# Plain fp32 matmuls with stationary weights cut into four column tiles of 32 weight columns, in a hybrid S5 and attention layer

## The edit

Each plain matmul of a 128x128 weight block becomes four, one for each 32 weight columns; each writes its own 32 partitions of the same PSUM columns. Operands, sums and the order of parts are as before, and so is the one signal per part.

```diff
+TC = 32
...
-                ins = mm(ps[:, bank_of(name), OWN * tile:OWN * tile + OWN], raw[i % RAWS][:, P * m:P * m + P], a[:, kt],
-                         start=kt == 0, stop=kt == last - 1)
+                for c in range(0, P, TC):
+                    ins = mm(ps[c:c + TC, bank_of(name), OWN * tile:OWN * tile + OWN],
+                             raw[i % RAWS][:, P * m + c:P * m + c + TC], a[:, kt], start=kt == 0, stop=kt == last - 1)
                 if m == 7:
                     ins.then_inc(w_used, 1)
```

## The program it belongs to

```python
def _mixer_inputs(x, norm_gain, w_in, q_gain, k_gain):
    h = _rmsnorm(x, norm_gain) @ w_in
    u, z_a, q, k, v, z_b, g_a, g_b = jnp.split(h, SPLITS, axis=-1)
...
def _merge(x, y_ssm, z_a, o_attn, z_b, g_a, g_b, w_glu, b_glu, w_out_a, w_out_b, w_o):
    g = jax.nn.gelu(y_ssm, approximate=False)
    br_a = g * jax.nn.sigmoid(g @ w_glu + b_glu) * jax.nn.silu(z_a)
    br_b = o_attn * jax.nn.silu(z_b)
    mixed = jax.nn.sigmoid(g_a) * (br_a @ w_out_a) + jax.nn.sigmoid(g_b) * (br_b @ w_out_b)
    return x + mixed @ w_o
```

## Baseline

| | before |
|---|---|
| median of 3 runs | 485.8 us |
| profiled execution | 484.92 us, span of its slowest core 482.9 us |
| spans of the cores | 473.2 to 482.9 us |
| mean granted TensorE clock | 0.970 to 0.990 of full speed |
| PE (matmul) busy | 452.0 us (94%), 3520 records |
| PEld (weight load) busy | 390.4 us (81%), 3520 records |
| DVE / ACT / POOL busy | 318.4 / 221.1 / 25.6 us |
| DMA | 121.95 MB, mean 253 GB/s |

### One profiled run, no edit

The page is one execution under the profiler, slowest core; times in us unless marked ns, Lnnn a source line. Parts: engine busy times, 40 slices in busy tenths (PEclk is TensorE's granted clock), DMA queues, the critical chain, the costliest instruction groups (busy, mean ns, idle before and its releaser), DMA issues.

```text
span 482.9 us, 8632 instructions; the slowest of 8 cores (473.2 to 482.9 us)
## 1 busy us (share of the span) xinstructions
PE 452.0 (94%) x3520; PEld 390.4 (81%) x3520; DVE 318.4 (66%) x599; ACT 221.1 (46%) x317; POOL 25.6 (5%) x47
## 2 busy tenths in 40 slices
PE   0899999999999979999999899999998997999994
PEld 0899889999898968979897568888697885688873
DVE  4899499433599758952754479989794449854441
ACT  4994143422375224631656673277333536533330
POOL 1110000000001100000001030000000000000000
PEclk9999599999999989999999899999998998999997
DMA  8997999995986988759756988899986997999980
GB/s 220 318 319 154 240 266 290 263 268 163 270 259 171 249 187 234 249 149 269 234 180 183 238 291 276 245 311 325 289 265 196 321 312 240 326 320 339 321 324 27
DMA packets 41895, 121.95 MB, mean 253 GB/s; under 512 B 12720, under 2 KB 13040, under 8 KB 41728
## 3 DMA queue, kind: packets, MB, share of 16 engines
q1 hardware_dynamic: 39376, 113.62, 78.6%
q0 software_dynamic: 2480, 7.78, 6.2%
HBM read 117.36 MB, written 4.01 MB: 251 GB/s over the span
## 4 chain that ended last, share of the span: by engine, by line
PE 82%; DMA 9%; ACT 3%; DVE 2%; issue 2%; SPq 0%; POOL 0%; ACTq 0%
PE ps L507 26%; PE ps L540 25%; PE ps L432 21%; DMA raw<-in_wts 7%; PE ps L570 3%; DMA x_rawB<-in_xB 2%; PE ps L621 2%; PE ps L582 2%; DVE w_lo L1006 1%; ACT w_hi L760 1%; PE ps L692 1%; ACT S L851 1%; PE ps L701 1%; PE ps L636 0%; PE ps L678 0%
## 5 line engine op out<-in xcount | busy, mean ns | idle before, releaser
L760 ACT ACTIVATE w_hi<-raw 128x1024 fp32r<-128x1024 f32 x124 | 130.8, 1057 | 209.2 <-DMA raw<-in_wts 192.6
L1006 DVE TENSOR_TENSOR w_lo<-raw,w_hi 128x1024 fp32r<-128x1024 f32 x124 | 150.6, 1223 | 106.1 <-ACT w_hi L760 104.6
L540 PEld LDWEIGHTS ps<-x_own,raw 128*128 128x128 f32 x768 | 93.3, 193 | 5.6 <-issue 0.3
L540 PE MATMUL ps<-x_own,raw 128*128 128x80 f32 x768 | 92.0, 273 | 0.0
L507 PE MATMUL ps<-w_hi,x_hiB 128*80 128x512 f32 x128 | 54.4, 425 | 0.2 <-DVE w_lo L1006 0.2
L507 PE MATMUL ps<-w_lo,x_hiB 128*80 128x512 f32 x128 | 51.4, 402 | 0.0
L507 PE MATMUL ps<-w_hi,x_loB 128*80 128x512 f32 x128 | 51.4, 402 | 0.0
L432 PE MATMUL ps<-x_hiB,w_hi 128*128 128x264 f32 x128 | 37.3, 291 | 13.7 <-DVE w_lo L1006 13.7
L432 PE MATMUL ps<-x_hiA,w_hi 128*128 128x264 f32 x128 | 37.3, 292 | 0.0
L432 PE MATMUL ps<-x_loB,w_hi 128*128 128x264 f32 x128 | 37.0, 289 | 0.0
L432 PE MATMUL ps<-x_hiB,w_lo 128*128 128x264 f32 x128 | 37.0, 289 | 0.0
(11 more groups left out here) (346 smaller groups left out, 686.6 us busy)
## 6 DMA issues: line engine op xcount, KB each, us to landing
raw<-in_wts SPq DMA_DIRECT2D x204, 512.0 KB, 6.6
x_rawB<-in_xB SPq DMA_DIRECT2D x4, 528.0 KB, 13.7
x_rawA<-in_xA SPq DMA_DIRECT2D x4, 528.0 KB, 14.2
u_scr<-ev POOLq DMA_DIRECT2D x8, 264.0 KB, 5.6
ub<-u_scr SPq DMA_DIRECT2D x32, 66.0 KB, 5.8
f_scr<-fsb POOLq DMA_DIRECT2D x1, 1024.0 KB, 12.7
cst<-in_c_in POOLq DMA_DIRECT2D x1, 1024.0 KB, 9.3
bias<-f_scr POOLq DMA_DIRECT2D x2, 384.0 KB, 11.0
```

The lines of the kernel that those rows point to most:

```text
L540: ins = mm(ps[:, bank_of(name), OWN * tile:OWN * tile + OWN], raw[i % RAWS][:, P * m:P * m + P], a[:, kt], start=kt == 0, stop=kt == last - 1)
L760: A(w_hi[k % HIS][:], raw[i % RAWS][:], ACT.Copy).then_inc(w_hi_done, 1)
L1006: v.tensor_tensor(w_lo[i % RAWS][:], raw[i % RAWS][:], w_hi[NTH[i] % HIS][:].bitcast(F32), ALU.subtract).then_inc(w_split, 1)
```

## Forecast, written ahead of the run

TensorE was taken to bound the kernel (82% of the chain), weight DMA close behind; of 41 us some 13 arrive, plus about 1 from a shorter last part: 485.8 - 14 = 472 us, range 459 to 491.

## Measured

Change in run time: +1.6%.

The kernel with four column tiles took 492.56 us (median of 4 runs, 489.98 to 493.4) against 484.92 us (4 runs, 483.81 to 486.04): a ratio of 1.0156, with an interval of 1.0101 to 1.0212. It is slower by some 1.6%; 472 us was forecast.

The account below looks back on a forecast made before the run.

Parts of the forecast that it names:

- supply of instructions: Across the kernel, 7,680 more instructions fetched beside a saturated DMA, where issue waits of up to 2.88 us stand already.
- Cost of a plain part: Each plain part, 64 records at L701's 19.2 ns: 1.23 us, 0.51 us less than 1.74 us.
- The saving in full: TensorE time over 80 plain parts at 0.51 us less each: 41 us, not all of which arrives.
- What the weight DMA lets through: Weight DMA passes half of 16 us before 260 us, quarter to third of 16 to 420, none after: some 13 us.
- slower side: Plain parts at L621's 34 ns a record: 2.16 us, 0.42 more; 80 give about 515 us; slower 0.19.
- the pace of a full queue: At L701, 127 records ran at 19.2 ns behind 12.66 us of slow records, perhaps only with a full instruction queue.

## Looking back

### Why the forecast of a gain was wrong

The forecast was 472 us, 14 us less, from 485.8. It came out at 492.56, beside 484.92 for the kernel before. The step that failed is the supply of instructions, which the sum put at nothing; the lower clock, which was not in the forecast at all, did the rest.

**Cost of a plain part: right.** It was priced at 19.2 ns a record from the one place that already used 32-column tiles, 1.23 us a part in place of 1.74. Measured: 1.24 us.

**The saving in full: too large.** 80 parts x 0.51 us gave 41 us. But a split part that follows a tiled part takes 1.55 us, where it took 1.39, so a pair saves 0.35 us and not 0.51: 72 pairs and 8 plain parts by themselves make 29 us. With two tiles of 64 columns, where TensorE hardly starves, its busy time fell by 30 us, from 452.0 to 422.2.

**What the weight DMA lets through: the sum right, in part by luck.** Counted was that 14 of 41 us arrive. With two tiles of 64 columns, at the same cost a part, the kernel took 468.41 us against 481.94, 13.5 us less, in the one execution in which no core's clock was low, and its chain moved to the weight transfers, from 7% to 16%; on another chip two such executions were 13 to 14 us faster. So 13.5 us of 30 arrived, a larger share of a smaller saving. The places fit: the last u matmul ended 8.8 us earlier (243.7 against 252.5 us, average of eight cores), where 8 us had been counted, and 6.1 us came behind it, where 5 to 6 had been; the two profiles are of different chips, which is worth some 3 us.

**Supply of instructions: the step that failed.** It was named as the strongest way to the slower side, and the forecast said itself that the 127 records at 19.2 ns might show the pace of a full queue; yet it stood at nothing in the sum. Those 127 records and their weight loads are one block of 256 instructions behind 12.66 us of slow records. When every plain part is cut so, 128 records and their weight loads ran in 2.42 us and the next block came 2.0 to 2.1 us later: 4.5 us for 128 records, 35 ns each. This is the main cause of the measured outcome. TensorE waited 14.4 to 27.0 us on issue, 1.4 to 2.9 before, and with half the tiles, which takes fewer instructions (32 records a part, not 64) at the same TensorE time, 5.6 to 6.6. On the chip where all three forms ran, the cores at normal clock took 475.1 us before, 464.9 with two tiles and 479.0 with four. With four tiles only in the last 48 plain parts the kernel was 1.85% slower (1.0144 to 1.0226), while in four of five executions no core's clock was low.

The slower side had been priced at 34 ns a record, which turned out to be the pace of a dense stretch, and at 515 us; its own terms, 485.8 and 80 x 0.42 us, add up to 519. Either was too high. In the pairs six long matmuls stand between two tiled parts, and TensorE takes 140 instructions in 2.79 us, 256 in 5.1 us. There the holes are farther apart, though they do not go: on the slowest core 1.2 to 2.0 us each, four times in the last 90 us.

**The clock: not in the forecast at all.** It took the clock of the kernel before for granted. With column tiles pairs of neighbouring cores were granted 0.81 for up to 160 us on end. On the chip where all forms ran, the cores with it took 487.5 us with four tiles and 481.0 with two, against 479.0 and 464.9 at normal clock: 8 us more where TensorE starves, 16 where it does not. At least one pair had a mean clock below 0.95 in 9 of 9 executions of the four tiles, 8 of 11 with two, 1 of 5 with four tiles in the last parts alone, and 2 of 15 of the kernel before. That ties it to the tiles, but not by a mechanism: in one execution it stood at 24 to 41 us, ahead of the first tiled matmul, where both kernels run the same code. A run with two tiles and one redundant wait ahead of each block, which was to tell pace from form, did not slow the matmuls. What sets it off stays open.

The Trainium skill, page "TensorE: Matmul & The Clock Gate", in its warning on the peak-current limiter, tells of a state of 13/16 of the clock that takes the whole die. The level agrees, 0.81. The whole die was at it once, in an execution of the kernel before with cores 0 to 3 at 0.81 to 0.84 (543.38 us), but not in the others: with four tiles cores 0 and 1 stood at 0.912 while 2 and 3, of the same die, had 0.965 and 0.975. Here the measurement decides.

How much each of the two is worth depends on the order in which they are taken away. From the forecast change (14 us less) to the one on that chip (10 us more) it is 24 us. At normal clock supply makes 14.1 of them (479.0 less 464.9) and the clock 8.5 on top (487.5 less 479.0); taken the other way round, the clock makes 16.1 (481.0 less 464.9) and supply 6.5 (487.5 less 481.0). Each alone undoes the gain: four tiles at normal clock are 4 us slower than the kernel before, and with two tiles the executions with a low clock had a median of 486.68 us against 481.94.

### What to carry to other kernels

Count instructions as a resource of their own: before a matmul is cut into small tiles, divide the instructions of a stretch by its new time, and take the supply from a long stretch, not from a burst behind slow work. Here 256 instructions in 4.5 us was the limit in a dense stretch; two tiles of 64 columns took the same TensorE time as four of 32 with half of their instructions. And look at the granted clock of every core before and after, since the slowest core sets the time: a change that saves a core 10 us can lose more on one pair of cores.

### What was not expected of the hardware

- Instructions arrive in blocks of 256 (16 KB packets), and when TensorE uses one up in 2.42 us in a dense stretch it stands idle for 0.9 to 2.9 us in the rows shown. The DMA share around such holes on the slowest core ran from 0.89 over 0.76 to 0.55 while they stayed at 2.0 to 2.3 us, so the share alone does not set their length; a stretch with an idle DMA was not tried.
- Between 64 and 32 columns the tile width hardly matters to the cost in time: 128 weight columns by 80 streamed took 1.74 us for eight fp32 matmuls whole, 1.26 us in tiles of 64 and 1.24 us in tiles of 32.
- A full-width stretch behind tiled ones is 0.16 us longer (1.55 against 1.39 us for the same six matmuls).
- One redundant wait instruction ahead of four records costs nothing that shows (1.26 us a part), eight of them 0.51 to 0.57 us.
- 0.81 of the clock mostly comes in pairs of cores, any pair, for stretches from 10 to 160 us.
